# Normalised input in two steps, through PSUM

**Trace summary.** One profiled execution on the slowest core, in us unless ns is written; L12 is line 12 of the kernel. 1 busy time (PEld: TensorE's weight loads), 2 busy tenths in 40 slices (PEclk: granted clock), 3 DMA queues, 4 the chain that ended last, 5 costly groups with the idle time before them and its releaser, 6 DMA issues.

```text
span 1478.7 us, 21500 instructions
## 1 busy us (share of the span) xinstructions
PE 1388.5 (94%) x6836; PEld 1149.7 (78%) x6836; DVE 712.9 (48%) x999; ACT 644.1 (44%) x1072; POOL 719.3 (49%) x532
## 2 busy tenths in 40 slices
PE   5998898998999999999979998989989999999997
PEld 4888786676988888888768887766779888888886
DVE  4406549934434444544473055498254334435444
ACT  3224256844444445422242343568444445443222
POOL 3545446864444444444235455468544444444442
PEclk9999899999999999999979999999989999999999
DMA  7332220011222233232133232200212322222223
GB/s 269 114 100 88 99 76 11 2 70 56 89 96 91 98 99 99 85 104 96 59 108 129 99 101 75 83 1 2 86 44 97 102 88 97 99 99 99 93 79 114
DMA packets 34883, 129.19 MB, mean 87 GB/s; under 512 B 3952, under 2 KB 4336, under 8 KB 34416
## 3 DMA queue, kind: packets, MB, share of 16 engines
q1 hardware_dynamic: 34800, 128.15, 25.5%
HBM read 126.04 MB, written 2.10 MB: 87 GB/s over the span
## 4 chain that ended last, share of the span: by engine, by line
PE 74%; issue 12%; DVE 6%; POOL 5%; ACT 2%; DMA 0%; DVEq 0%; POOLq 0%; ACTq 0%; SPq 0%
PE bank L1585 33%; PE bank L1271 15%; PE bank L1619 15%; PE bank L1286 5%; POOL w_lo L474 3%; DVE s_bias L1079 2%; DVE pt_l L849 1%; PE bank L1546 1%; ACT E L720 1%; PE bank L1370 1%; POOL rstd L488 1%; PE bank L1471 1%; PE bank L1525 1%; PE bank L1450 1%; PE bank L1451 1%
## 5 line engine op out<-in xcount | busy, mean ns | idle before, releaser
L481 POOL TENSOR_TENSOR w_lo<-raw,w_hi 128x1024 fp32r<-128x1024 f32 x152 | 365.2, 2405 | 455.6 <-ACT w_hi L589 258.8
L1585 PE MATMUL bank<-act_hi,w_hi 128*128 128x512 f32 (+2 forms) x752 | 287.0, 382 | 4.2 <-DVE act_lo L849 4.2
L1585 PE MATMUL bank<-act_lo,w_hi 128*128 128x512 f32 (+2 forms) x752 | 286.4, 381 | 0.0
L1585 PE MATMUL bank<-act_hi,w_lo 128*128 128x512 f32 (+2 forms) x752 | 286.3, 381 | 0.0
L583 ACT ACTIVATE w_hi<-raw 128x1024 fp32r<-128x1024 f32 x132 | 139.1, 1058 | 321.4 <-PE bank L1271 154.3
L474 POOL TENSOR_TENSOR w_lo<-raw,w_hi 128x1024 fp32r<-128x1024 f32 x68 | 165.1, 2440 | 109.6 <-ACT w_hi L583 109.1
L1212 DVE SCALAR_TENSOR_TENSOR cv<-bank,par,cv 128x511 f32<-128x511 f32 x88 | 66.0, 750 | 232.9 <-ACT cv L807 232.7
L1271 PE MATMUL bank<-w_hi,act_hi 128*128 128x512 f32 (+1 forms) x448 | 170.4, 380 | 1.1 <-POOL w_lo L474 1.0
L1271 PE MATMUL bank<-w_lo,act_hi 128*128 128x512 f32 (+1 forms) x448 | 169.3, 378 | 0.0
L1271 PE MATMUL bank<-w_hi,act_lo 128*128 128x512 f32 (+1 forms) x448 | 168.5, 376 | 0.0
L1585 PEld LDWEIGHTS bank<-act_hi,w_hi 128*128 128x128 f32 x752 | 143.0, 190 | 30.2 <-issue 5.0
(11 more groups left out here) (169 smaller groups left out, 2342.1 us busy)
## 6 DMA issues: line engine op xcount, KB each, us to landing
raw<-wstream SPq DMA_DIRECT2D x224, 512.0 KB, 3.3
g_rest<-gains SPq DMA_DIRECT2D x2, 1536.0 KB, 11.2
x<-x_in SPq DMA_DIRECT2D x4, 512.0 KB, 7.9
x_out<-x SPq DMA_DIRECT2D x4, 512.0 KB, 2.6
g_mix_pre<-gains SPq DMA_DIRECT2D x3, 512.0 KB, 4.9
const<-consts SPq DMA_DIRECT2D x1, 1030.0 KB, 12.6
par<-pars SPq DMA_DIRECT2D x2, 235.0 KB, 7.3
const<-consts SPq DMA_DIRECT2D x1, 224.0 KB, 5.5
```

The source lines that it names most:

```text
L481: nc.gpsimd.tensor_tensor(w_lo[:, s, :], raw[:, s, :], r32(w_hi[:, s, :]), ALU.subtract).then_inc(lo_ready, 1)
L1585: last = mm(bank[:, s, first:end], a, v, start=(k == 0 and n == 0), stop=(k == KD - 1 and n == 2))
```

**Starting point.**

| what | value |
|---|---|
| time, median of 3 runs (lowest to highest) | 1480.03 us (1479.7 to 1480.3) |
| span of the profiled execution | 1478.7 us |
| TensorE (PE) busy | 1388.5 us, 94% |
| VectorE (DVE) busy | 712.9 us, 48% |
| ScalarE (ACT) busy | 644.1 us, 44% |
| GpSimd (POOL) busy | 719.3 us, 49% |
| ScalarE, high part of a chunk (line 583) | 1058 ns each, 132 of them |
| chain that ended last: PE, issue, DVE, POOL, ACT | 74%, 12%, 6%, 5%, 2% |

**Task.**

```python
def rms_norm(x, g):
    y = x * lax.rsqrt(jnp.mean(x * x, axis=-1, keepdims=True) + RMS_EPS)
    return y * g

for l in range(DEPTH):                                   # DEPTH = 2
    h = rms_norm(x, ln_mix_pre[l])
    proj = h @ w_in[l]
    ...                                                  # retention and sparse attention on proj
    mix = jnp.concatenate([y_ret, y_nsa], axis=-1) @ w_out[l]
    x = x + rms_norm(mix, ln_mix_post[l])
    h = rms_norm(x, ln_ffn_pre[l])
    f = conv_ffn(h, ffn_w_up[l], ffn_conv_w[l], ffn_conv_b[l], ffn_w_down[l])
    x = x + rms_norm(f, ln_ffn_post[l])
```

**Change tried.** ScalarE gets a new step `scale_pre` behind each `square_pre`. It waits for the tile's `rstd` and writes x times `rstd` into the two banks that the transposes will later fill, 512 columns each. VectorE then multiplies each half by the norm's weights, from the bank into `h`.

```diff
+        x_scaled = sem("x_scaled", 16)
...
+            def scale_pre(layer, n, t, rs, col):
+
+                act.wait_ge(rstd_step, upto(rstd_step, layer, rs + 2))
+                for half in range(2):
+                    nc.scalar.activation(bank[:, t + 4 * half, :], x[:, t, 512 * half:512 * half + 512], ACT.Copy,
+                                         scale=rstd[:, col:col + 1]).then_inc(x_scaled, 1)
+
...
                     square_pre(l, t, SQ_PRE1(t))
+                    scale_pre(l, t, t, RS_PRE1(t), 4 * t)
                     hi(l, t)
...
                         square_pre(l, t, SQ_MID[what, t])
+                        scale_pre(l, 4 + t, t, RS_MID[what, t], 4 * t + 2)
...
                 if n % 4 >= 2:
                     dve.wait_ge(h_turned, upto(h_turned, layer, n - 1))
-                dve.wait_ge(rstd_step, upto(rstd_step, layer, rs + 2))
-                nc.vector.scalar_tensor_tensor(out=h[:, t % 2, :], in0=x[:, t, :], scalar=rstd[:, col:col + 1],
-                                               in1=gain, op0=ALU.mult, op1=ALU.mult).then_inc(h_ready, 1)
+                for half in range(2):
+                    cols = slice(512 * half, 512 * half + 512)
+                    dve.wait_ge(x_scaled, upto(x_scaled, layer, 2 * n + half + 1))
+                    last = nc.vector.tensor_tensor(h[:, t % 2, cols], bank[:, t + 4 * half, :], gain[:, cols], ALU.mult)
+                last.then_inc(h_ready, 1)
```

**Effect.** New time over old: 1.0173, so slower.

The changed kernel takes 1505.31 us (1504.51 to 1507.49) beside 1480.16 us of the kernel before (medians of four runs each): ratio 1.0173, 95% interval 1.0161 to 1.0186. It is slower by 25 us, 10 more than forecast and outside the range. The profiled execution spans 1504.2 us, 25.5 more than before.

The account below looks back on a forecast made before the run. TensorE, busy for 94% of the span, was taken to have little idle time to make losses good: 4.4 + 5.5 us in the starts plus 2 x 2.5 in the middles, 15 us, gave 1495 us, between 1488 and 1500.

Parts of the forecast that it names:

- That VectorE gains over a microsecond per tile: Layer's start: from rstd to h, two ScalarE copies and one trailing 0.7 us take 1.8 us in place of 3.0.
- the strongest way to the other side: Weight chunks have enough slack and earlier h gains 1.5 us in each of four stretches: 1474 us; chance of faster 0.07.
- That the start closes a loop of 5.4 us per tile: Layer's start: rstd 0.9, scaling 1.1, high part 1.06 and low part 2.37 follow one another, about 5.4 us per tile.
- 4.4 us in the start of layer 0 and 5.5 in that of layer 1: Layer 0: low part 3 ends at 28.4 us, TensorE formerly went on at 23.99; layer 1: no wait for input's load.
- Nothing for the clock: Whole kernel: the forecast's sum holds only starts and middles, with no term for a change of TensorE's clock.
- 2.5 us in the middle: Middle of each layer: TensorE's up projection, which waits for the rests of tile 2, loses 2.5 us per layer.
- a slide of ScalarE's list by 3 to 4 us of which the faster VectorE returns one: Middle: two scalings waiting for rstd delay chunks, squares and halves by 3 to 4 us; faster VectorE returns one.

**Why the prediction was right in its mechanism and short in its size.**

The main cause: ScalarE works its list in order, and the change put a wait for `rstd` into it, ahead of work that TensorE needs sooner than it needs `h`. With the scaling turned into a plain copy at the same places, without that wait (VectorE waits and multiplies by `rstd` instead), the kernel took 1480.56 us, 1.0005 of the time before (0.9995 to 1.0014), against 1505.31 us with it. That run also shortened each ScalarE operation from 682 to 584 ns, 3 us of work in all.

The prediction named this wait and added up 15 us for it. Its sum failed in three terms: the middle of a layer was put at 2.5 us and lost 4.0; the slower clock behind longer waits was left out and cost 1.5 us per layer; the two starts were put at 9.9 us and lost 11.6. Step by step, with delays of TensorE's instructions against the same ones of the kernel before:

- **That VectorE gains over a microsecond per tile:** right (two times 692 ns for 3027), but the whole kernel gained nothing from it. With the wait gone and VectorE's product still short, the time was that of before. In the start of layer 0 TensorE waited for the chunk all the same, and this start took 0.9 us more, that of layer 1 took 1.4 us less, the middles changed by 0.0 and -0.1. So leaving this gain out of the starts cost the forecast little, and the strongest way to the other side, 1474 us (earlier `h` gains 1.5 us in each of four stretches), didn't come about.
- **That the start closes a loop of 5.4 us per tile (low part of a weight chunk, rstd, scaling, high part of the next):** right; low parts start 5.5 to 5.6 us apart. With the chunk put ahead of the scaling in ScalarE's list, chunk 3, the last of the start, reached TensorE at 23.96 us in layer 0 (23.99 before the change, 29.37 with it), and the whole kernel took 1491.07 us.
- **4.4 us in the start of layer 0 and 5.5 in that of layer 1:** 5.4 and 6.2 measured. The scaling was priced by a copy of the same size, 1.1 us; it takes 1.3, and it also held up the first chunk, so that low part 0 began at 10.29 and not 9.9 us. For layer 1 the forecast gave no sum, only a reckoning.
- **Nothing for the clock:** the term that was left out, without a reason. Behind the longer waits (1.99 and 3.86 us) the granted clock fell to half for some 3 us of dense work, in both layers: 1.5 us each.
- **2.5 us in the middle, a slide of ScalarE's list by 3 to 4 us of which the faster VectorE returns one:** 4.0 us measured, in both layers and in each kernel that kept the wait there, 8 us by itself (1487.92 us with the change in the middle alone). The slide was too small and the return the wrong one. The forecast counted two scalings ahead of the halves; three stand in the list ahead of the weight chunks, with waits of 0.94, 1.88 and 0.93 us, and the chunks slid by 5.4 us in each layer. The 1.88 was lengthened by one `rstd` that took 1.50 us in place of 0.55, while VectorE added the branch to x. VectorE's shorter product returned nothing: the transposes of tile 2 were done at 376.36 us, and the halves of tiles 1 and 2 began only at 377.62, behind ScalarE's list. What softened the slide was 1.48 us in which ScalarE had stood idle there before the change. The plain copy without the wait slid the list by 1.3 us, which fits into that room, and there the middle lost nothing.

By terms: the starts 11.6 in place of 9.9, the clock 3.0 in place of none, the middles 8.0 in place of 5.0. The other 3 us added up in the attention of both layers (0.8 and 2.6, less 0.4 at the end). No kernel changes code there, and the same stretches moved by -1.6 to +3.4 us in single traces of the three kernels of the experiments, the +3.4 in one that is no slower than before. In the changed kernel the same instructions kept TensorE busy there for 2.0 and 2.6 us longer (263.0 for 261.0 us, 262.9 for 260.3); whether the change causes any of it stays open.

**What to carry to other kernels.**

Moving half of an operation to another engine moves its wait too. Before work is put into an in-order list, look at what stands behind it there and who needs that; here 21 us of waiting, on a ScalarE that had been busy for 44% of the span, went with a loss of 25 us. A copy that doesn't need the late operand can go early, and the multiplication by it can go to an engine whose list holds nothing more urgent behind it; here that only brought back the time of before. And a longer wait of the main engine isn't yet a loss: TensorE waited 4.5 us for the same rests in the kernel that lost 4.0 us there and in the one that lost nothing.

**What the runs showed of the hardware.**

- A ScalarE copy of 128x512 from SBUF to PSUM took 584 ns plain and 682 ns with a scale per partition.
- VectorE's product from a bank took 692 ns on average. With the scaling put behind the chunk, two of them ran from 13.64 us in 1.30 us, inside GpSimd's subtraction of 12.94 to 15.30 us. The one-step product of two SBUF operands took 1.29 us before the change with no subtraction beside it (from 7.62 us) and 3.46 us beside one (from 752.44 us). The Trainium skill ("SBUF — State Buffer", section "Who interferes with whom") states that a VectorE instruction with two SBUF inputs contends with a GpSimd one that reads SBUF, and one with a single SBUF input, outside the two-port modes, doesn't; these rows agree.
- The granted clock fell not in the wait but about a microsecond after TensorE had resumed, so the price was paid on dense work. With the scaling behind the chunk, a wait of 2.46 us was followed by such a fall in layer 0 (0.72 over 24 to 30 us) and one of 2.01 us in layer 1 was not; with the plain copy, one of 2.14 us in layer 0 was (0.72 over 24 to 30 us). One of 1.05 us before the change was not.
